# Sixteen cache copies moved from GpSimd in the FFN to ScalarE in the projection and the prompt attention

## The chip, the core and the metric

One NeuronCore of a Trainium2 chip runs the whole kernel as one launch, all in float32. The metric is the device time of that launch in microseconds, lower is better. Three runs of the kernel before took 2691.23, 2691.64 and 2692.23 us.

Names used below: PE is TensorE (PEld its weight loads), ACT is ScalarE, DVE is VectorE, POOL is GpSimd, SP is SyncE. A "q" behind a name (POOLq) is the engine's queue of instructions, which also issues DMAs. SP and ACT issue on hardware DMA queues, POOL on a software one; the 16 DMA engines of the core serve all of them.

## The reference

One decoder layer is computed for a prompt of 2048 rows and for 8 samples of 4 new rows each (width 1024). Cut to what matters:

```
h = rms_norm(x, norm1_g) * (1 + scale1) + shift1        # shift, scale, gate from c @ w_ada + b_ada
q, k, v, u = split(h @ w_in)                             # q, k, v: 8 heads x 64; u: 512 channels
q, k = rms_norm(q, q_gain), rms_norm(k, k_gain)          # per head
o_att = three dilated windows (128,1), (512,4), (2048,16), merged by their softmax weights
y_ssm = S5 state space over u, GELU, GLU
x1 = x + gate1 * (concat(rms_norm(o_att), rms_norm(y_ssm)) @ w_out)
y = x1 + gate2 * ((silu(h2 @ w_gate) * (h2 @ w_up)) @ w_down)
```

For the samples the attention reads the old caches, and the kernel also has to return the caches moved on by four rows:

```
k_all = concatenate([cache_k, k], axis=1)                # (8, 2048 + 4, 8, 64)
k_sample = k_all[:, 4:]                                  # the same for v_sample
```

So each of `k_sample` and `v_sample` is, for each of 8 samples, rows 4 to 2047 of the old cache (2044 rows of 2 KB, 4088 KB, one contiguous piece from HBM to HBM) and then the 4 new rows (8 KB). The first part depends on nothing that the kernel computes.

## The kernel before, in words

The kernel is a row of stages, each with its own block of code for every engine, which the engines walk through in a written order and keep in step with semaphores.

**Projection** (`front_stage`). 17 tiles of rows (16 of 128 rows, one with the 32 sample rows). For a tile, PE makes four column groups (c = 0 to 3: q, k, v, u; 24 matmuls each, line 946) into `p_out_ps`. The order of ACT in tile n is: Square of q and k (line 863, which first waits until q and k of tile n-1 are stored, `d_qk`), copy of the transposed next tile (`turned`, line 818), a root (867), `turned_weights` (828), `norm(n + 2)` (805, 809), `out_v` (835), `out_u` (842). DVE then norms q and k in place (line 1222, `qk_normed`); PE waits for that before column group 0 of tile n+1, which overwrites the bank. POOL multiplies q and k by their gains (`gained`, line 1256), and SP stores v, q, k and u and loads x (lines 737, 739, 740, 754, 669), in this order.
In tiles 1 to 4 PE also does one slice of the modulation's product c @ w_ada after each column group (`pair`, line 930). Its weights come in 1 MB pieces through one buffer `p_ring`, each in two DMAs of 512 KB that SP issues (`load_pair`, line 676) once the slice before is done.
From tile 6 on POOL makes, behind the gain of each tile, one or two of 16 tables of the state space (`table`, lines 1290 to 1295) and stores each (line 1298, 512 KB to `scratch_zc`); a table first waits until the store of the one before has landed. One table is made in tile 6, two in tile 7, one in 8, two in 9 and in 10, one in 11, two in 12, one in 13, two in 14 and in 15. Powers for the tables are made in tile 5 and ahead of the table in tile 11 (`powers`), and `load_octet` issues 8 small loads in tiles 1, 5 and 9.

**State space**, then **prompt attention** (`attention_parts`): 48 blocks of 128 queries (16 for each of the three dilations), each in two half steps i (n = i // 2, quad = i % 2). Per half step PE makes scores (377), DVE the masked maxima (483, 487), ACT the exponentials (444), PE transposes them (388), ACT and DVE copy those to SBUF (437, 470), PE multiplies with v (406). The finished block is turned back (414), copied by DVE into one of four slots of `a_o` (`o_out`, 493) and stored by POOL (line 305). DVE may begin the maxima of block n+4 only when the store of block n has landed, because they write the slot. SP loads q and k of the first 16 blocks three ahead, v four ahead.

**Sample attention** and **merge** (output projection, residual) follow, then the **FFN** (`ffn_parts`): four blocks of 512 rows, each with 11 pairs of hidden columns (line 2728) and the product with w_down (line 2749). SP streams the weights through 8 buffers. POOL (`pool_part`, line 2641 on) waits until the merge has stored its rows, loads the residual rows of a block (2655), issues four of the sixteen cache copies at pairs 1, 4, 6 and 9 of the block (`move`, lines 2646 and 2647: the 4088 KB part and the 8 KB tail), and stores the results (2679). The semaphore `d_m` counts all 32 copies and is waited for once, at the end.

## Time and profile before

| | |
|---|---|
| three runs | 2691.23, 2691.64, 2692.23 us |
| the profiled execution's own time | 2692.48 us |
| its span | 2690.7 us |
| PE busy | 2618.1 us |
| DVE, ACT, POOL busy | 1887.0, 1290.2, 373.6 us |
| 4088 KB copies in FFN | 16, issued from 1316.7 to 2506.6 us, 14.4 us to landing |
| DMA, mean over the span | 176 GB/s |

A row of the profile gives start and duration in microseconds, the engine, the line of kernel.py, the operation, output<-input by the program's names, and in brackets the idle time before it with what ended it. "To landing" is the time from an issue to the completion signal. The stages lie at about 60 to 478 us (projection), 478 to 593 (state space), 593 to 900 (prompt attention), 900 to 1000 (samples), 1000 to 1300 (merge) and 1303 to 2690 (FFN).

### The profile page before, as it was taken

The page shows a single profiled execution, that of the slowest core. Times are in us where ns is not written, and L with a number is a line of the kernel's source. Part 1 is how long each engine was busy: PE and PEld are TensorE (multiplying, and loading weights), DVE is VectorE, ACT ScalarE, POOL GpSimd, SP SyncE. Part 2 cuts the span into 40 slices and gives each one's busy share as a digit, 9 for nine tenths or more (in the row PEclk, how much of TensorE's full clock was granted, in tenths as well). Part 3 has the DMA queues.
Part 4 walks back from the last instruction along what each step waited for, and adds up shares of the span by engine and source line. Part 5 has one row for each costly group of instructions (what it writes and reads, how often), then busy time and mean ns, then how long its engine had stood idle before and what let it go on. Part 6 is the DMA issues. An engine that isn't in the chain of part 4 may idle for free.

```text
span 2690.7 us, 46777 instructions
## 1 busy us (share of the span) xinstructions
PE 2618.1 (97%) x18021; PEld 2251.1 (84%) x18021; DVE 1887.0 (70%) x3500; ACT 1290.2 (48%) x2508; POOL 373.6 (14%) x535
## 2 busy tenths in 40 slices
PE   6999999999999999999899999999999999999998
PEld 3678888777787778778899989999899998999976
DVE  6647887557767558677888568885687867787644
ACT  4212221337889556665555444554445544455432
POOL 2107787430001000000000000000000000000000
PEclk8999999999999989999999999999999999999999
DMA  9663334853333896443855646656456564565521
GB/s 336 199 201 114 120 120 141 282 182 121 123 121 110 338 354 208 154 158 120 264 169 173 219 128 185 181 157 230 131 178 180 168 212 144 169 175 159 168 94 58
DMA packets 340183, 473.93 MB, mean 176 GB/s; under 512 B 31553, under 2 KB 252993, under 8 KB 331378
## 3 DMA queue, kind: packets, MB, share of 16 engines
q1 hardware_dynamic: 320968, 353.78, 40.9%
q0 software_dynamic: 16544, 116.29, 13.0%
q8 instruction: 144, 2.36, 0.4%
q10 hardware_dynamic: 2450, 0.87, 0.1%
q14 instruction: 77, 0.63, 0.1%
HBM read 390.09 MB, written 147.37 MB: 200 GB/s over the span
## 4 chain that ended last, share of the span: by engine, by line
PE 72%; ACT 3%; DVE 2%; issue 1%; DMA 0%; ACTq 0%; SPq 0%; DVEq 0%
PE f_ps L2728 31%; PE f_ps L2749 18%; PE c_ps_w L2165 7%; PE a_o_ps L406 2%; PE a_s_ps L377 2%; PE a_t_ps L388 2%; PE c_ps_glu L2140 2%; PE b_ps_t L1787 1%; ACT a_probs L444 1%; PE a_o_ps L414 1%; PE b_ps_s L1799 1%; PE b_ps_o L1824 1%; PE a_t_ps L357 1%; PE b_ps_p L1809 1%; PE c_ps_mT L2149 0%
## 5 line engine op out<-in xcount | busy, mean ns | idle before, releaser
L2728 PE MATMUL f_ps<-f_x,f_ws 128*128 128x256 f32 (+1 forms) x7392 | 894.8, 284 | 13.1 <-ACT f_us L2856 6.4
L2728 PEld LDWEIGHTS f_ps<-f_x,f_ws 128*128 128x128 f32 x7392 | 893.5, 189 | 14.4 <-issue 10.3
L2749 PE MATMUL f_ps<-f_ws,f_ws 128*128 128x512 f32 x2112 | 483.5, 390 | 0.0
L2749 PEld LDWEIGHTS f_ps<-f_ws,f_ws 128*128 128x128 f32 x2112 | 395.7, 188 | 91.9 <-issue 8.4
L946 PE MATMUL p_out_ps<-p_w,p_hT 128*128 128x512 f32 x1620 | 379.8, 392 | 1.1 <-DVE p_qk L1222 1.1
L946 PEld LDWEIGHTS p_out_ps<-p_w,p_hT 128*128 128x128 f32 x1620 | 300.9, 188 | 73.0 <-issue 11.6
L2910 DVE TENSOR_TENSOR f_ws<-f_raw,f_ws 128x1024 fp32r<-128x1024 f32 x176 | 215.1, 1222 | 189.6 <-ACT f_ws L2841 187.7
L2910 DVE TENSOR_TENSOR f_ws<-raw,f_ws 128x1024 fp32r<-128x1024 f32 x176 | 215.0, 1222 | 181.6 <-ACT f_ws L2841 179.6
L2841 ACT ACTIVATE f_ws<-f_raw 128x1024 fp32r<-128x1024 f32 x176 | 185.8, 1057 | 242.2 <-PE f_ps L2749 139.3
L2841 ACT ACTIVATE f_ws<-raw 128x1024 fp32r<-128x1024 f32 x176 | 185.8, 1057 | 236.2 <-PE f_ps L2749 134.3
L444 ACT ACTIVATE a_probs<-a_probs,a_o 128x256 f32<-128x256 f32 (+1 forms) x384 | 171.1, 451 | 1.6 <-DVE a_o L487 1.6
L2856 ACT ACTIVATE f_us<-f_ps 128x256 f32<-128x256 f32 (+1 forms) x264 | 101.2, 385 | 144.0 <-PE f_ps L2728 141.2
L487 DVE CUSTOM_DVE_ANT_0 a_probs<-a_s_ps,a_mask 128x256 f32<-128x256 f32 (+1 forms) x384 | 117.7, 364 | 60.7 <-issue 58.7
L2165 PE MATMUL c_ps_w<-c_wout_h,c_mT 128*128 128x512 f32 (+1 forms) x544 | 130.8, 397 | 1.8 <-ACT c_mT L2269 1.8
L2165 PEld LDWEIGHTS c_ps_w<-c_wout_h,c_mT 128*128 128x128 f32 (+1 forms) x544 | 98.6, 183 | 27.7 <-ACT c_mT L2269 2.3
L2910 DVE TENSOR_TENSOR f_ws<-f_a,f_ws 128x1024 fp32r<-128x1024 f32 x88 | 107.2, 1218 | 4.7 <-ACT f_ws L2841 4.7
L863 ACT ACTIVATE p_qk<-p_out_ps 128x1024 f32<-128x1024 f32 (+1 forms) x17 | 17.4, 1025 | 172.3 <-PE p_out_ps L946 172.3
L2841 ACT ACTIVATE f_ws<-f_a 128x1024 fp32r<-128x1024 f32 x88 | 92.0, 1045 | 7.3 <-PE f_ps L2728 7.3
L406 PE MATMUL a_o_ps<-a_probsT,a_v 128*64 128x128 f32 x1200 | 86.7, 281 | 0.2 <-DVE a_probsT L470 0.2
L2679 POOL DMA_DIRECT2D out_dram<-f_yp x7 | 5.4, 777 | 576.4 <-DVE f_yp L3006 479.1
L388 PE MATMUL a_t_ps<-ident,a_probs 128*128 128x128 f32 x600 | 83.9, 277 | 0.2 <-ACT a_probsT L437 0.2
L1216 DVE TENSOR_REDUCE p_hss<-p_qk 128x16 f32<-128x1024 f32 (+1 forms) x17 | 20.7, 1219 | 87.7 <-ACT p_qk L863 87.5
(375 smaller groups left out, 3702.7 us busy)
## 6 DMA issues: line engine op xcount, KB each, us to landing
out_dram<-in_cache_k_dram POOLq DMA_DIRECT2D x8, 4088.0 KB, 14.4
out_dram<-in_cache_v_dram POOLq DMA_DIRECT2D x8, 4088.0 KB, 14.4
raw<-in_w_gate_dram SPq DMA_DIRECT2D x88, 256.0 KB, 4.1
raw<-in_w_up_dram SPq DMA_DIRECT2D x88, 256.0 KB, 4.6
f_raw<-in_w_gate_dram SPq DMA_DIRECT2D x88, 256.0 KB, 4.1
f_raw<-in_w_up_dram SPq DMA_DIRECT2D x88, 256.0 KB, 4.6
f_raw<-in_w_down_dram SPq DMA_DIRECT2D x88, 256.0 KB, 3.1
raw<-in_w_down_dram SPq DMA_DIRECT2D x88, 256.0 KB, 3.2
```

The lines of the kernel that those rows point to most:

```text
L377: mm = pe.matmul(bank[:, at:at + blocks * QB], turned_q, keys(kW, half, pair, n, blocks), start=True, stop=True)
L388: mm = pe.transpose(bank[:, c * QB:(c + 1) * QB], pr[:, n % 2, hd, b * QB:(b + 1) * QB], ident[:, :])
L406: mm = pe.matmul(o_ps[n % 2][e * HD:(e + 1) * HD, pair * QB:(pair + 1) * QB], v[:, (n - (blocks - 1 - b)) % 4, hd * HD:(hd + 1) * HD], prT ...
L444: e = act.activation(pr[:, n % 2, hd, 0:w], pr[:, n % 2, hd, 0:w], ACT.Exp, scale=-1.0, bias=o[:, n % ORING, AW + hd:AW + hd + 1], accum_o ...
L487: mx = dve.tensor_tensor_reduce(pr[:, n % 2, hd, 0:w], s_ps[quad][hd % 2][:, at:at + w], mask[n // BLOCKS][:, 2 * QB - w:], -SCALE, 3e38, ...
L946: mm = pe.matmul(out, hT[:, n % 2, a, k, :], w[b][k][:, c * 512:(c + 1) * 512], start=(k == 0 and i == 0), stop=(k == KT - 1 and i == 2))
L2165: mm = pe.matmul(ps_w[0:r, cols], mT[:, a, k, 0:r], w_out(b, k)[:, cols], start=(i == 0 and k == 0), stop=(i == 2 and k == KT - 1))
L2728: mm = pe.matmul(ps[place % 8][:, 0:w], ws[s % SLOTS][:, y, j * 512 + k * 128:j * 512 + (k + 1) * 128], x_half(b, p, z)[:, k], start=(p < ...
L2749: mm = pe.matmul(ps[down_bank(b, h, j)][:, :], ws[(s + 1) % SLOTS][:, y, at + j * 128:at + (j + 1) * 128], ws[s % SLOTS][:, z, at:at + 512 ...
L2841: act.activation(slot_half(s, 0), src, ACT.Copy).then_inc(w_hi, 1)
L2856: act.activation(us[:, j, i, 0:w], ps[pair_bank(b, n, "A", j) % 8][:, 0:w], ACT.Copy).then_inc(copied, 1)
L2910: sub = lambda out, x, y: dve.tensor_tensor(out, x, y, ALU.subtract)
```

## The change

The 4088 KB copies leave POOL's program in the FFN. ACT issues ten of them in the projection, one per tile in tiles 4 to 13, between `norm(n + 2)` and `out_v(n)`, and the other six in the prompt attention at the end of half steps 9, 19, 29, 39, 49 and 59. They are signalled on a semaphore of their own, `caches_moved`. The sixteen 8 KB tails stay on POOL, all at the start of its FFN program ahead of the first load of residual rows. POOL's last waits count both. No copy passes through the chip's memory, before or after; nothing else is changed.

```diff
@@ -464,6 +464,8 @@
                         turned_out(act, move, u)
             if quad == 0 and i >= 4:
                 oT_out((i - 4) // 2)
+            if i % 10 == 9 and i // 10 < len(CACHE_MOVES) - FRONT_MOVES:
+                move_cache(act, t, const, FRONT_MOVES + i // 10)
 
     def dve_part(dve):
         def move(dst, src):
@@ -527,6 +529,16 @@
 
 def bc(ap, shape):
     return ap.broadcast_to(shape)
+
+
+CACHE_MOVES = [(src, out, s) for src, out in (("cache_k", "k_sample"), ("cache_v", "v_sample")) for s in range(NB)]
+FRONT_MOVES = 10
+
+
+def move_cache(eng, t, const, i):
+
+    src, out, s = CACHE_MOVES[i]
+    eng.dma_start(t[out][s, 0:PAST - TS, :], t[src][s, TS:PAST, :]).then_inc(const["caches_moved"], 16)
 
 
 def front_stage(nc, t, const, keep):
@@ -869,6 +881,8 @@
                     turned_weights(n - 1)
                 if n + 2 < LAST:
                     norm(n + 2)
+                if 4 <= n < 4 + FRONT_MOVES:
+                    move_cache(act, t, const, n - 4)
                 if n < LAST:
                     out_v(n)
                     out_u(n)
@@ -2639,12 +2653,10 @@
         return {"load_raw": lambda r: load_raw(sp, r), "first_rows": first_rows, "main": main}
 
     def pool_part(pool):
-        moves = [(src, new, out, s) for src, new, out in (("cache_k", "k_new", "k_sample"), ("cache_v", "v_new", "v_sample")) for s in range(NB)]
-
-        def move(i):
-            src, new, out, s = moves[i]
-            pool.dma_start(t[out][s, 0:PAST - TS, :], t[src][s, TS:PAST, :]).then_inc(d_m, 16)
-            pool.dma_start(t[out][s, PAST - TS:PAST, :], t[new][s * TS:(s + 1) * TS, :]).then_inc(d_m, 16)
+        def move_tails():
+            for new, out in (("k_new", "k_sample"), ("v_new", "v_sample")):
+                for x in range(NB):
+                    pool.dma_start(t[out][x, PAST - TS:PAST, :], t[new][x * TS:(x + 1) * TS, :]).then_inc(d_m, 16)
 
         def load_rows(b, h):
             cols = slice(h * 512, (h + 1) * 512)
@@ -2659,11 +2671,9 @@
 
         all_stored(pool, h2_stored)
         all_stored(pool, x1_stored)
+        move_tails()
         for b in range(FB):
             load_rows(b, 0)
-            for i in range(4):
-                pool.wait_ge(product, 4 * (b * NPAIRS + (1, 4, 6, 9)[i]))
-                move(4 * b + i)
             if b == FB - 1:
                 pool.wait_ge(made, product_end(FB * NPAIRS - 1, PRODUCTS - 1, 1))
                 load_sample_rows(0)
@@ -2679,7 +2689,8 @@
                 pool.dma_start(t["y_prompt"][b * 512:b * 512 + 512, cols].rearrange("(j p) n -> p j n", p=128), yp[:, :, :]).then_inc(d_y, 16)
                 if b == FB - 1:
                     pool.dma_start(t["y_sample"][:, cols], ys[96:128, :]).then_inc(d_y, 16)
-        pool.wait_ge(d_m, 16 * 4 * NB)
+        pool.wait_ge(d_m, 16 * 2 * NB)
+        pool.wait_ge(const["caches_moved"], 16 * len(CACHE_MOVES))
         pool.wait_ge(d_y, 16 * 2 * FB)
 
     def pe_part(pe, merge):
@@ -3213,7 +3224,7 @@
         const.update(ahead_at=at - 2 * A_IN * AW * 4, a_q=M.at("a_q", [128, A_IN, AW], at - 2 * A_IN * AW * 4), a_k=M.at("a_k", [128, A_IN, AW], at - A_IN * AW * 4),
                      q_loaded=[P.sem(f"q_loaded{x}") for x in range(A_IN)], k_loaded=[P.sem(f"k_loaded{x}") for x in range(A_IN)],
                      y_stored=P.sem("y_stored"), tails_stored=P.sem("tails_stored"))
-        const.update(o_stored=P.sem2("o_stored"), h2_stored=P.sem2("h2_stored"), windows_moved=P.sem("windows_moved"),
+        const.update(o_stored=P.sem2("o_stored"), h2_stored=P.sem2("h2_stored"), windows_moved=P.sem("windows_moved"), caches_moved=P.sem("caches_moved"),
                      **{"pool_" + v: P.sem("pool_" + v) for v in ("bias", "gain", "octet", "zero", "table", "att")})
         with ExitStack() as front:
             F = Pool_(nc, front)
```

## Rows read from the trace of the kernel before

**Rows 1.** Part 1 of the page: engine, busy us, share, instructions.

```profile
PE 2618.1 (97%) x18021; PEld 2251.1 (84%) x18021; DVE 1887.0 (70%) x3500; ACT 1290.2 (48%) x2508; POOL 373.6 (14%) x535
```

**Rows 2.** Windows: stretch, length, busy us (count) by engine, clock, DMA share, GB/s.

```profile
190.00:415.00 225.00, 225.00 (x1056) 184.01 (x1055) 175.80 (x234) 47.49 (x81) 165.20 (x213) 1.00 0.35 117
720.00:830.00 110.00, 109.95 (x1060) 91.83 (x1060) 73.51 (x354) 89.84 (x320) 9.18 (x17) 1.00 0.42 129
1376.00:1390.00 14.00, 14.00 (x121) 14.00 (x120) 10.30 (x14) 7.60 (x14) 0.99 (x2) 1.00 0.88 302
1400.00:1414.00 14.00, 14.00 (x120) 14.00 (x120) 11.97 (x15) 7.23 (x11) 0.00 (x0) 1.00 0.53 144
```

**Rows 3.** Chain of waits in order of time: start us, us, what; FFN.

```profile
1303.08 208.96 PE f_ps L2728 x1752
...
1644.47 207.52 PE f_ps L2728 x1752
```

**Rows 4.** DMA of 1376 to 1389 us: busy tenths in 40 slices, then queues.

```profile
DMA  0000099550000099500000999050000699690000
...
q0 software_dynamic: 64, 4.19, 93.2%
q1 hardware_dynamic: 32, 0.02, 0.5%
```

**Rows 5.** Timelines (start us, us, what), then line L676 between 181 and 182 us.

```profile
176.99 0.29 ACT L809 ACTIVATE p_ss<-p_ss,eps 128x1 f32<-128x1 f32 x1
...
187.59 1.07 PE L930 MATMUL p_psX<-p_ring,p_cT 128*32 128x512 f32 x8
...
L676 SPq DMA_DIRECT2D p_ring<-in_w_ada_dram x2: 328/381/434, 181.2 to 181.5; - x2
...
DMA to landing us min/median/max: 4.6/5.1/5.5
```

**Rows 6.** Timeline of ACT and DVE, projection tile 10 and the next.

```profile
319.47 1.03 ACT L863 ACTIVATE p_qk<-p_out_ps 128x1024 f32<-128x1024 f32 x1 [10.28 <-PE p_out_ps L946]
...
323.14 1.22 DVE L1222 TENSOR_TENSOR p_qk<-p_out_ps,p_hss 128x1024 f32<-128x1024 f32 x1
...
323.72 0.30 ACT L809 ACTIVATE p_ss<-p_ss,eps 128x1 f32<-128x1 f32 x1
...
343.34 1.02 ACT L863 ACTIVATE p_qk<-p_out_ps 128x1024 f32<-128x1024 f32 x1 [10.29 <-PE p_out_ps L946]
```

**Rows 7.** Timeline of POOL in the projection; in brackets idle before and releaser.

```profile
267.79 1.05 POOL L1290 TENSOR_TENSOR p_ring<-z_ab 128x512 f32<-128x512 f32 x1 [2.51 <-DMA scratch_zc<-p_ring]
...
275.04 0.75 POOL L1298 DMA_DIRECT2D scratch_zc<-p_ring  x1 [0.30 <-POOL p_ring L1295]
...
300.58 2.38 POOL L1256 TENSOR_TENSOR p_qk<-p_qk,p_gain_qk 128x1024 f32<-128x1024 f32 x1 [11.74 <-DVE p_qk L1222]
...
420.25 2.38 POOL L1256 TENSOR_TENSOR p_qk<-p_qk,p_gain_qk 128x1024 f32<-128x1024 f32 x1 [4.52 <-DVE p_qk L1222]
```

**Rows 8.** Timelines in the prompt attention.

```profile
734.80 0.06 DVE L483 MEMSET a_gate<- 1x1 f32 x1 [1.31 <-DMA scratch_o<-a_o]
...
777.44 0.60 ACT L437 ACTIVATE a_probsT<-a_t_ps 128x512 f32<-128x512 f32 x1
...
779.46 0.54 POOL L305 DMA_DIRECT2D scratch_o<-a_o  x1 [6.26 <-DVE a_o L493]
...
785.88 0.06 DVE L483 MEMSET a_gate<- 1x1 f32 x1
...
787.24 0.69 DVE L470 COPY a_probsT<-a_t_ps 128x512 f32<-128x512 f32 x1
...
790.05 1.09 PE L406 MATMUL a_o_ps<-a_probsT,a_v 128*64 128x128 f32 x16
```

**Rows 9.** One line, L665: duration ns min/median/max, first and last start.

```profile
L665 SPq DMA_DIRECT2D p_raw<-in_w_in_dram x8: 435/2244/6762, 9.5 to 24.5; - x8
```

## The prediction

> **What bounds the kernel now.** I read the busy shares first, then the windows by stage, the chain of waits in order of time, the DMA windows, and last the timelines of single engines. TensorE is busy 97% of the span [rows 1]: 225.00 of 225 us in the projection and 109.95 of 110 us in the second pattern of the prompt attention [rows 2]. In the FFN the chain is a block of L2728 matmuls of 207.5 to 209.0 us, four times, each followed by an L2749 block, and nothing between them [rows 3]. So time is lost only where TensorE is made to wait, and won only where it waits now.
>
> **What is removed from the FFN.** The sixteen 4088 KB copies lie there beside TensorE. In the 14 us that begin with one of them TensorE is busy 14.00 us with 121 matmuls; in a like stretch without one 14.00 us with 120 [rows 2]. The pace is the same. The first block is 1.4 us longer than the second though both have copies [rows 3], and I grant those 1.4 us to the edit: -1.4 us. The bounds are 0 and -6 (four times 1.4). The sixteen tail copies go out in a row ahead of the first `load_rows`: 16 issues of 0.50 us (two take 0.99 us in [rows 2]) make POOL 8 us late for a transfer whose result is wanted some 270 us later. Cost 0.
>
> **What one copy is for the others.** From the issue at 1376.42 the strip shows four bursts, at 1377.6, 1380.5, 1383.5 and 1386.2, and the queue has 64 packets for 4.19 MB: each engine gets four packets of 65 KB, one each 3 us [rows 4]. They fill the engines from 1.2 to 12.9 us after the issue. In that stretch the other busy queue gets 32 packets in all, two per engine [rows 4]: a transfer of many small packets advances by about one packet per engine and burst, and is in effect held until the copy ends. I take this "12 us shutter" for the ACT queue as well. In the FFN it falls on weights with spare buffers. In the new places it falls on transfers that somebody waits for.
>
> **The issue itself.** Sixteen issues on ACT. The trace has no such copy from ACT. Lower bound: 0.5 us, as POOL's [rows 2]. Upper: an L665 issue by SP, behind 9 MB in its queue, took up to 6.8 us [rows 9], and a queue that holds the engine until the data is gone would take 12 us. I take 0.5 us, because a copy is only four packets per engine. In the projection ACT idles over 2 us right behind the new place; in the attention it has 0.4 to 1.4 us after each half step. Cost 0.
>
> **Projection, tile 4.** ACT issues at 176.99 + 0.29 = 177.3, shutter 178.5 to 190.2. The last two 512 KB pieces of w_ada go out at 181.2 and 181.5, land after 4.6 to 5.5 us, that is at 186.7, and TensorE uses them at 187.59 [rows 5]. Behind the shutter about three quarters of their data has still to move, 2 us, and 1.7 us to land: 194.2. TensorE, without an idle moment here, loses **6.6 us** (bounds 0 and 9).
>
> **Projection, tiles 5 to 13.** The cycle of a tile is 343.34 - 319.47 = 23.9 us. ACT's Square begins it; q and k are normed 4.9 us later (323.14 + 1.22), and the copy is issued 4.55 us after the Square (323.72 + 0.30) [rows 6], shutter +5.7 to +17.5. TensorE starts the next tile's q columns 12 us after the Square, so a late Square costs only what exceeds 7.1 us. The next Square waits until q and k of this tile are stored: 3.2 us from the end of POOL's gain (0.1 to the issue, 0.9 for two, 2.1 to land), or +20.5 when the shutter holds them; both are in time.
>
> The weak spot is POOL. It makes the tables z_T (about 9 us each), stores each with 512 KB, and waits for that store before the next: 2.5 us beyond the issue now [rows 7]; and the gain of q, k stands in the same queue. It has 11.7 us to spare at 300.58, then none until 420.25, where it idles 4.5 us [rows 7]; in between (tiles 9 to 13) it has eight tables, one octet load (5 us) and one build of powers (17.6 us). With a shutter in every tile:
> the second table store of tile 7 (275.04) falls into shutter 8 and lands at 290 instead of 278, so table 3 ends at 299; its store loses its last third to shutter 9 and lands at 311, 3 us after POOL would begin table 4. Table 4 is stored at 319 in the open, table 5 at 331, in shutter 10: landed 339 instead of 334. Table 6 is stored at 347, one us before shutter 11: landed 362. Table 7 ends at 370, and only then comes the gain of tile 11, 22 us late: q and k land at 375.6 instead of before 367.25, Square 12 is 8.4 us late, TensorE loses 1.3. Powers and table 8 to 400, gain 12 at 402.3, landed 405.5, Square 13 is 12.9 late: 5.8 lost. Table 9's store at 410 falls into shutter 13 and lands at 424.5, table 10 ends at 434, gain 13 at 436.6, landed 439.8, Square 14 (415.3 + 7.1 = 422.4) is 17.4 late: 10.3 lost. There is no copy after tile 13 and POOL catches up by tile 16 but for some 6 us, of which I charge 3 at the hand-over to the state space (bounds 0 and 6). Sum 1.3 + 5.8 + 10.3 = **17.4**, and **3**. Bounds 0 (every store happens to miss the shutter; at most 28 us of POOL's idle time then absorb the rest) and 35 (all eight stores of tiles 9 to 13 held by some 9 us, less the idle time and the 7.1).
>
> **Prompt attention, six copies.** The output ring has four slots: DVE's first maximum of block n+4 (L483) waits until block n is stored. At the copy of half step 49 ACT is done at 777.44 + 0.60 = 778.0, the store is issued at 779.46, the slot is wanted at 785.88 [rows 8]. Shutter 779.2 to 790.9; the store has about four packets per engine, one per burst: landed 791.9, 6.0 us late. DVE copies at 787.24 to 787.93, and TensorE takes that at 790.05, or its bank 0.4 us earlier [rows 8]: slack 1.7, lost 4.3. By the same working, from the same two rows of each, at half step 39 (store 746.56, wanted 754.07) 3.4, at 29 (713.81, 721.08) 4.0, at 59 (issued 1 us before the copy; the next store is held) 0.7; at 9 and 19 the period is 8.3 us, the store only 3.1 late, the slack 2.9: 0.2 each. Together **12.8** (bounds 3, if the store slips in ahead, and 26, if no slack counts). The q, k, v loads of the same stretch have 15 to 25 us between issue and use and bear a 13 us hold.
>
> **Sum.** 6.6 + 17.4 + 3 + 12.8 - 1.4 = +38.4 us. The profiled execution took 2692.5 us (span 2690.7), 0.8 over the median of 2691.64, so from the median 2691.6 + 38.4 = 2730.
>
> **Rivals.**
> *Hidden (chance 0.13).* The phases of stores and shutters fall kindly. For it: DVE once waited 1.31 us for such a store, slowed by other loads, and TensorE did not stop [rows 2, 8]; DMA is 35% busy in the projection. Against: five of the ten table stores from tile 7 to 13 meet a shutter in my walk, and it takes two in a row to use up POOL's idle time. What remains is the pair of w_ada, or part of it, and a few us: 2694 to 2704.
> *Small packets (0.12).* If the ACT queue cuts the copy by its 2 KB rows, nothing is shut, others are slowed at most twofold: the pair lands about 3 us later (2 lost), a table store 2 us later, inside POOL's idle time, output stores inside the slack; the longer issue costs a few us. 2692 + 2 to 12: 2699.
> The Trainium skill would point there ("DMA: Bandwidth & Descriptors", section "Why a DMA increments its semaphore by 16 and not by 1"): an engine count must divide the slowest dimension, and a descriptor is one run of the last one. With 2044 rows that would be 14 engines with 146 descriptors each. The row on POOL's copy shows 64 packets on 16 engines instead, so the trace speaks against it for POOL; for ACT no row here tells.
> *ACT is held (0.12).* Each issue keeps ACT until the data is gone, 12 us. In the projection ACT has the idle time; in the attention it idles about 2 us of 6.5 to 8.3 per block, so six copies cost some 9 us each in place of the stores' 12.8: 2730 - 13 + 54 = 2771. Decided by whether four packets per engine fill a queue; L665's first issues at 0.4 us say no.
> *The other side (0.04).* The copies do slow the FFN: weights late behind the shutter at the block boundaries, where TensorE waits 13 us in all. If all went (-13) and the front hid everything, 2679 to 2686. Against: [rows 2] shows TensorE at full pace during a copy, and its waits there are for ACT and DVE.
>
> **Numbers.** Forecast (shutter on POOL's tables, w_ada and output stores) 0.59, its own range 2706 to 2760. One execution differs from the next by about 0.2% (5.4 us), the bound for "no change". Faster 0.04; same 0.11 (a third of Hidden and half of Small packets, up to 2697); slower 0.85. The range 2698 to 2768 leaves out the lower ends of the two kind cases and the end of the held one.
>
> **What would show it.** Right: ACT's copy issues of 0.5 us; in the projection a TensorE wait for p_ring of about 6 us in tile 4; POOL waits for scratch_zc of 8 to 12 us and L863 waiting for a DMA around tiles 12 to 14; DVE L483 waiting 3 to 6 us for scratch_o six times; FFN blocks all 207.5 us. Wrong: copy packets of 2 KB; ACT issues of several us; or a POOL that still idles at tile 14. The largest single risk is the cascade of the tables, where a shift of 2 us in a phase changes a term by 10.

## The result, and the profile after

The changed kernel takes 2771.57 us (median of 4 runs, 2771.31 to 2773.39) against 2691.93 us (2691.23 to 2693.57) on the same chip: ratio 1.0296, 95% interval 1.0279 to 1.0314, so 79.6 us more. The forecast was 2730, with 2768 as its upper end: right in sign and in the three waits that it named, but the loss is twice the forecast one.

The first use of a stage's TensorE operation cuts the span into stages. The profiled executions have spans of 2690.7 and 2769.5 us.

| stage, from first use to first use | before, us | after, us | difference |
|---|---|---|---|
| projection and state space, to the first a_s_ps | 598.0 | 630.5 | +32.5 |
| prompt attention, to the first b_ps_t | 302.0 | 349.2 | +47.2 |
| sample attention, to the first c_ps_w | 110.9 | 108.8 | -2.1 |
| the rest: output, FFN | 1679.8 | 1681.0 | +1.2 |

TensorE's busy time on the page answers [rows 1], with 17 us more; the windows answer [rows 2]. The last line but one is the whole prompt attention.

```profile
PE 2635.5 (95%) x18021; PEld 2263.3 (82%) x18021; DVE 1875.3 (68%) x3500; ACT 1291.1 (47%) x2508; POOL 360.6 (13%) x519
```

```profile
190.00:448.00 258.00, 239.65 (x1104) 193.91 (x1104) 163.89 (x242) 50.15 (x85) 157.33 (x210) 0.96 0.76 258
630.00:980.00 350.00, 307.57 (x2882) 240.42 (x2881) 216.97 (x1019) 254.18 (x907) 30.83 (x55) 0.94 0.55 185
1400.00:1414.00 14.00, 14.00 (x121) 14.00 (x120) 11.97 (x16) 7.92 (x13) 0.00 (x0) 1.00 0.53 141
```

The same stage of the kernel before:

```profile
598.00:900.00 302.00, 293.02 (x2877) 231.99 (x2877) 216.46 (x1017) 253.77 (x907) 30.82 (x55) 1.00 0.41 130
```

Read the two attention rows together. Outside its busy time TensorE has 42.4 us after and 9.0 before: 33.4 us more idle. And the same matmuls (2882 and 2877 records) were busy 307.6 us in place of 293.0, with a mean granted clock of 0.94 in place of 1.00: 14.6 us more. 33.4 + 14.6 = 48.0 is the stage's loss (47.2 from first use to first use; the windows end up to 0.8 us apart from these).

The chain in the FFN, to set beside [rows 3]. The first block is 1.1 us longer than it was and the second the same, without the copies beside them:

```profile
1380.57 210.08 PE f_ps L2739 x1752
...
1723.09 207.56 PE f_ps L2739 x1752
```

What was waited for, first in the projection and state space (60 to 625 us), then in the prompt attention; columns: total us, times, longest.

```profile
ACT p_qk L875 <- DMA out_dram<-p_qk: 74.7, 5, 21.9
POOL p_ring L1304 <- DMA scratch_zc<-p_ring: 61.2, 11, 16.1
PE p_psX L944 <- DMA p_ring<-in_w_ada_dram: 9.7, 4, 8.2
...
DVE a_gate L485 <- DMA scratch_o<-a_o: 51.1, 6, 11.4
```

All three waits that the prediction named are there, each longer than it had them: up to 8.2 us for w_ada (it said about 6), 16.1 for a table store (8 to 12), 11.4 at the gate (3 to 6). The ScalarE issues are as it had them: 0.52 us each, and a copy lands 15 to 20 us later. This is the one line that issues them:

```profile
L541 ACTq DMA_DIRECT2D out_dram<-in_cache_k_dram x8: 518/519/625, 178.2 to 374.1; - x8
L541 ACTq DMA_DIRECT2D out_dram<-in_cache_v_dram x8: 518/518/560, 398.2 to 879.3; - x8
...
DMA to landing us min/median/max: 14.9/16.5/19.6
```

One copy in the attention, that of half step 39, in the DMA strip of 795 to 816 us (it answers [rows 4]):

```profile
DMA  9802699997995008973009996019994322869976
...
q10 hardware_dynamic: 80, 4.19, 50.7%
q1 hardware_dynamic: 639, 2.14, 38.3%
q0 software_dynamic: 155, 0.53, 6.6%
```

4.19 MB in 80 packets: the 64 large ones of [rows 4] and 16 small ones. It is the shutter again, on ScalarE's queue, but two other queues are at work inside it (q1, SyncE's loads of 2.14 MB, and q0, GpSimd's store), and the bursts come later and last longer than in the FFN. What the store behind it (line L305) and VectorE's gate (L485) made of it answers [rows 8]; the bracket is the idle time before and what ended it:

```profile
797.55 0.54 POOL L305 DMA_DIRECT2D scratch_o<-a_o  x1 [6.48 <-DVE a_o L495]
804.35 0.54 POOL L305 DMA_DIRECT2D scratch_o<-a_o  x1 [6.26 <-DVE a_o L495]
```

```profile
801.33 0.06 DVE L485 MEMSET a_gate<- 1x1 f32 x1
...
815.48 0.06 DVE L485 MEMSET a_gate<- 1x1 f32 x1 [11.43 <-DMA scratch_o<-a_o]
```

That store took 17.8 us from issue to landing. The six held ones took 14.1, 14.0, 15.1, 17.8, 15.6 and 14.2 us; the same six in the kernel before took 2.3, 2.9, 3.2, 7.3, 2.8 and 2.3 (all 48 there took 2.3 to 7.5). So each took 10.5 to 12.8 us more than its own time, 11.7 in the mean. Each of the 96 gates can be set beside its own in the kernel before. The distance between the two kernels is 32.56 us up to the first held store and then grows in six steps only, at the gates that waited:

| copy at half step | 9 | 19 | 29 | 39 | 49 | 59 |
|---|---|---|---|---|---|---|
| wait at the gate, us | 6.26 | 6.15 | 8.91 | 11.43 | 9.52 | 8.85 |
| lost for good, us | 5.6 | 5.1 | 7.7 | 10.2 | 10.3 | 8.3 |
| forecast, us | 0.2 | 0.2 | 4.0 | 3.4 | 4.3 | 0.7 |

The loss is nearly the wait. That looks as if there were no slack at all; the windows around the wait at half step 29 say otherwise:

```profile
765.00:770.00 5.00, 3.44 (x35) 2.73 (x33) 0.00 (x0) 1.05 (x2) 0.00 (x0) 1.00 0.90 299
770.00:775.00 5.00, 1.04 (x4) 0.71 (x5) 2.44 (x19) 1.67 (x9) 0.00 (x0) 0.68 1.04 327
775.00:780.00 5.00, 5.00 (x39) 3.82 (x40) 2.34 (x10) 2.49 (x10) 0.54 (x1) 0.64 0.52 154
780.00:785.00 5.00, 5.00 (x46) 4.04 (x43) 3.42 (x19) 4.38 (x17) 0.25 (x1) 1.00 0.41 142
...
815.00:820.00 5.00, 2.94 (x12) 2.07 (x13) 4.52 (x24) 2.97 (x13) 0.12 (x1) 0.50 0.58 157
```

TensorE idles 5.5 us of the 8.9 that VectorE waits, so there is slack. It then takes up its work at a mean granted clock of 0.64, matmuls of L406 that took 1.09 us a group take 1.98, and only after 780 it is back at 1.00. The last row is the same moment behind the gate of half step 39.

In the projection ScalarE's Square begins every tile (L875, it answers [rows 6]). Before, a tile takes 23.9 us from tile 6 on. After (excerpt: tiles 5, 11, 12, 14, 16):

```profile
211.51 1.03 ACT L875 ACTIVATE p_qk<-p_out_ps 128x1024 f32<-128x1024 f32 x1 [22.00 <-PE p_out_ps L960]
...
366.59 1.02 ACT L875 ACTIVATE p_qk<-p_out_ps 128x1024 f32<-128x1024 f32 x1 [21.86 <-DMA out_dram<-p_qk]
393.91 1.03 ACT L875 ACTIVATE p_qk<-p_out_ps 128x1024 f32<-128x1024 f32 x1 [14.37 <-DMA out_dram<-p_qk]
...
445.08 1.03 ACT L875 ACTIVATE p_qk<-p_out_ps 128x1024 f32<-128x1024 f32 x1 [13.80 <-DMA out_dram<-p_qk]
...
497.09 1.02 ACT L875 ACTIVATE p_qk<-p_out_ps 32x1024 f32<-32x1024 f32 x1 [4.88 <-PE p_out_ps L960]
```

The steps between Squares, less those of the kernel before: tile 5 +10.5, tile 8 +0.5, 9 -0.5, 11 +11.6, 12 +3.4, 13 +0.4, 14 +2.8, 15 -2.6, 16 +5.9 us; the others 0.3 at most. Behind tile 11 stands GpSimd, held twice in a row (it answers [rows 7]):

```profile
328.75 1.05 POOL L1304 TENSOR_TENSOR p_ring<-z_ab 128x512 f32<-128x512 f32 x1 [7.78 <-DMA scratch_zc<-p_ring]
...
353.05 1.05 POOL L1304 TENSOR_TENSOR p_ring<-z_ab 128x512 f32<-128x512 f32 x1 [16.11 <-DMA scratch_zc<-p_ring]
```

And behind tile 5 the pair of w_ada, which TensorE has 9.5 us after 187.59 [rows 5], and then at half pace (1.94 us for the group that took 1.07):

```profile
197.08 1.94 PE L944 MATMUL p_psX<-p_ring,p_cT 128*32 128x512 f32 x8 [8.21 <-DMA p_ring<-in_w_ada_dram]
```

### The profile page after: what moved, and what is told of

Read it like the earlier page. It is cut to its first block, busy times and chain, and to the rows that moved or that the text cites. A ratio compares the mean times of both kernels' runs of the same rounds, so it can differ in the third digit from the quotient of the medians.

```text
span 2769.5 us, 46777 instructions
## 1 busy us (share of the span) xinstructions
PE 2635.5 (95%) x18021; PEld 2263.3 (82%) x18021; DVE 1875.3 (68%) x3500; ACT 1291.1 (47%) x2508; POOL 360.6 (13%) x519
## 4 chain that ended last, share of the span: by engine, by line
PE 66%; DMA 4%; DVE 3%; ACT 2%; issue 2%; ACTq 0%; DVEq 0%; SPq 0%
PE f_ps L2739 31%; PE f_ps L2760 17%; PE c_ps_w L2179 6%; DMA scratch_o<-a_o 3%; PE c_ps_glu L2154 2%; PE a_o_ps L406 2%; PE a_t_ps L388 1%; PE b_ps_t L1801 1%; PE a_s_ps L377 1%; ACT a_probs L444 1%; PE b_ps_o L1838 1%; PE b_ps_s L1813 1%; PE a_o_ps L414 1%; DVE a_probs L489 1%; PE b_ps_p L1823 1%
## 5 line engine op out<-in xcount | busy, mean ns | idle before, releaser
L2739 PEld LDWEIGHTS f_ps<-f_x,f_ws 128*128 128x128 f32 x7392 | 894.3, 189 | 14.6 <-issue 10.5
L875 ACT ACTIVATE p_qk<-p_out_ps 128x1024 f32<-128x1024 f32 (+1 forms) x17 | 17.4, 1024 | 203.3 <-PE p_out_ps L960 128.6
L388 PEld LDWEIGHTS a_t_ps<-ident,a_probs 128*128 128x128 f32 x600 | 68.3, 145 | 40.1 <-DVE a_probsT L472 19.7
## 6 DMA issues: line engine op xcount, KB each, us to landing
out_dram<-in_cache_k_dram ACTq DMA_DIRECT2D x8, 4088.0 KB, 16.1
```

The costliest lines, as they stand in the source:

```text
L388: mm = pe.transpose(bank[:, c * QB:(c + 1) * QB], pr[:, n % 2, hd, b * QB:(b + 1) * QB], ident[:, :])
L2739: mm = pe.matmul(ps[place % 8][:, 0:w], ws[s % SLOTS][:, y, j * 512 + k * 128:j * 512 + (k + 1) * 128], x_half(b, p, z)[:, k], start=(p < ...
```

## The experiments

All times are differences of medians to the kernel before on the same chip. Copies that a version doesn't issue from ScalarE stay with GpSimd in the FFN, as before; only the last version leaves them out. The edits are cut to the lines that matter.

**The two halves of the change.** One has only the ten copies of the projection; its edit stands here. The other has only the six of the attention: IN_TILE is empty and IN_STEP maps the half steps 9 to 59 to copies 10 to 15.

```diff
-FRONT_MOVES = 10
+IN_TILE = {4: 0, 5: 1, 6: 2, 7: 3, 8: 4, 9: 5, 10: 6, 11: 7, 12: 8, 13: 9}
+IN_STEP = {}
-                if 4 <= n < 4 + FRONT_MOVES:
-                    move_cache(act, t, const, n - 4)
+                if n in IN_TILE:
+                    move_cache(act, t, const, IN_TILE[n])
```

> Ten copies on ScalarE in projection tiles 4 to 13 as in the changed kernel; the other six stay on GpSimd in the FFN. Shutter theory with two separate victims (SP's and POOL's transfers in the projection, output slots in the attention): the loss of the projection alone, 32 us, so 2692 + 32 = 2724 (2718 to 2730), and no DVE wait for scratch_o above 2 us. Rival (the copies still under way or the late projection harm the attention too, the losses interact): 2735 or more here, with a smaller rest in the attention-only kernel.

> Only the six copies of the prompt attention are on ScalarE, ten stay on GpSimd in the FFN. Shutter theory: the loss of the attention alone, 47 us, 2739 (2732 to 2745), DVE L483 waiting about 50 us for scratch_o in six places. Rival (interaction): 2725 or less.

Projection only: 2725.07 us, +33.7 (ratio 1.0124, 1.0109 to 1.0139). Attention only: 2738.22 us, +46.8 (1.0173, 1.0158 to 1.0188), with gate waits as in the changed kernel (51.4 us, six times, longest 11.4). Together +80.5, the whole change is +79.6. Both halves lie in their expected ranges; they add, and neither was hidden by the other.

**A fifth slot for the output ring.** The gate waits for the store of four blocks ago; with five slots for that of five. Six attention copies, as in the half before. To make room the edit also moves the buffers beside the ring and has one of the masks made later (not shown).

```diff
-    ORING = 4
+    ORING = 5
-                dve.wait_ge(o_stored[n % 2], 16 * ((n - ORING) // 2 + 1))
+                dve.wait_ge(o_stored[(n - ORING) % 4], 16 * ((n - ORING) // 4 + 1))
```

> As the attention-only kernel, but a_o has five slots instead of four, so that DVE wants a slot one block (6.5 to 8.3 us) later. Theory (the waits for the store of a slot are the whole loss, 8.5 us each): six waits of 0 to 3 us stay, 2692 + 3 to 15. Rivals: the loss comes from v, q, k loads held by the copies, or from ScalarE's place in the order: then the time stays at 2735 to 2740.

2710.05 us, +18.7 (1.0068, 1.0053 to 1.0083). The store was the larger wait: 28 of 46.8 us go with the slot. But +3 to +15 is missed, and the chain of waits shows what came next. The gate still waited 5.3 us in two places, and TensorE now stopped four times ahead of the product with v: 4.2 us in two stops that the profile puts to v loads, and 9.0 us in two more for which it names no releaser. The v loads on the chain:

```profile
793.09 17.36 DMA a_v<-out_dram
...
821.48 18.22 DMA a_v<-out_dram
```

The forecast had let the q, k and v loads "bear a 13 us hold". These two took 17 and 18 us from issue to landing.

**The same copies one half step later,** at half steps 10, 20 to 60.

```diff
-IN_STEP = {9: 10, 19: 11, 29: 12, 39: 13, 49: 14, 59: 15}
+IN_STEP = {10: 10, 20: 11, 30: 12, 40: 13, 50: 14, 60: 15}
```

> As the attention-only kernel, but each copy is issued one half step later (steps 10, 20, ... 60 instead of 9, 19, ... 59). The store of the block before goes out 1.5 to 2.5 us ahead of the copy and escapes; the next store comes 4 to 6 us after the copy, not 1.5 to 2.4. Theory (the slot is free about 16.5 us after the copy's issue, whoever is held): the waits shrink by 3 to 4 us each, from 8.5 to about 5, and the time to 2692 + 25 to 33. Rival (any held store costs the same, phase has no part): 2739.

2725.45 us, +34.0 (1.0124, 1.0108 to 1.0141); gate waits 39.6 us, seven times, longest 8.6. That is 1 us above the expected 25 to 33, and below the 2739 of the rival by which phase has no part: this shift is worth 13 us of 47 and is no cure. Other phases weren't run.

**One copy by itself,** at half step 39, where the forecast had 3.4 us.

```diff
+IN_TILE = {}
+IN_STEP = {39: 13}
```

> One copy by ScalarE, at half step 39 of the prompt attention, fifteen with GpSimd in the feed-forward. Theory (the held store lands some 18 us after its issue; TensorE idles for the lateness less 2 to 3 us of slack and then runs about 2 us longer at a lower granted clock): the gate waits 10 to 12 us once, before + 9 to 11, about 2702. Rival, the forecast's working (landed 12.4 us after the issue, slack 1.7): + 3.4. Rival, six copies together load the engines and each alone is milder: + 5 to 7.

2704.86 us, +12.5 (1.0044, 1.0029 to 1.0059), above the expected 9 to 11; in its trace the distance to the kernel before grows by 10.0 us at this gate and nowhere else in the attention. The store took 18.0 us to land. The gate and the window:

```profile
765.59 0.06 DVE L485 MEMSET a_gate<- 1x1 f32 x1 [11.63 <-DMA scratch_o<-a_o]
```

```profile
760.00:770.00 10.00, 2.82 (x12) 1.94 (x13) 4.41 (x24) 2.85 (x11) 0.01 (x1) 0.59 0.60 205
770.00:780.00 10.00, 10.00 (x88) 8.28 (x88) 6.56 (x30) 7.98 (x28) 1.07 (x2) 0.90 0.34 122
```

A single copy, with no other near it, costs what it cost among six (10.2). The working of the forecast fails at this step, and not for want of counting how copies add.

**Which copies of the projection cost what.** Five versions, told by the tiles in which ScalarE issues a copy.

```diff
+IN_TILE = {4: 0, 5: 1, 6: 2, 7: 3, 8: 4}
+IN_TILE = {9: 0, 10: 1, 11: 2, 12: 3, 13: 4}
+IN_TILE = {6: 0, 7: 1, 8: 2, 9: 3, 10: 4, 11: 5, 12: 6, 13: 7}
+IN_TILE = {4: 0, 5: 1}
+IN_TILE = {6: 2, 7: 3, 8: 4}
```

> Only five of the sixteen copies are issued by ScalarE, after the Square of projection tiles 4 to 8; the other eleven stay with GpSimd in the feed-forward. Theory (each copy holds the smaller transfers behind it; the cost is what those delay): the ring pair waits for a w_ada load under the first copies once or twice, as in the changed kernel's trace where the Square of tile 5 came 10.5 us later, and the table stores held by the copies of tiles 7 and 8 cost little, since the wait of the Square on the table's sums only begins at tile 10 or 11. Before + 9 to 14 us: about 2703. Rival, the cost is the same for every copy (33.7 us for ten, so 3.4 each): before + 17, about 2708. Rival, the cost is all in the chain of table stores: before + 0 to 3.

> The other half: five copies by ScalarE after the Square of projection tiles 9 to 13, eleven with GpSimd in the feed-forward. Theory: each copy holds one table store of GpSimd by 6 to 16 us, and the Square that waits for the stored sums starts later by most of it; no weight load of the ring pair is due there. With the ten copies this part cost about 22 us (33.7 less the 10 to 11 of tile 5). GpSimd comes to tile 9 without the lateness that the copies of tiles 7 and 8 gave it, so something less: before + 14 to 22 us, about 2710. Rival, same cost for every copy: + 17, not told apart by the time, but then the waits on the stored sums would not carry it. Rival, the cascade needs the early copies (the slack is eaten first): before + 0 to 8.

> As the version with ten copies in the projection (+ 33.7 us), but without those of tiles 4 and 5, which were in front of the last w_ada loads; eight copies in tiles 6 to 13, eight with GpSimd in the feed-forward. Theory: the Square of tile 5 no longer waits (10.5 to 11 us), the chain of table stores and stored q and k stays: before + 21 to 25 us, about 2715. Rival, the time goes by the number of copies: 8 of 10, + 27. Rival, what is gained at tile 5 is lost again later, since GpSimd meets the same copies: + 33.

> Two copies by ScalarE, in projection tiles 4 and 5, fourteen with GpSimd in the feed-forward. Theory: they hold the last w_ada loads and nothing else that is waited for, since GpSimd's first table comes after them: the Square of tile 5 is 10.5 us late and every later one by as much and no more: before + 10 to 12, about 2703. Rival, the same cost for each copy (33.7 / 10): before + 7. Rival, the forecast's working (the held pair lands 2 us after the copy): before + 6.6.

> Three copies by ScalarE, in projection tiles 6 to 8, thirteen with GpSimd in the feed-forward. Theory (late tables cost without any wait for a store: they push GpSimd's arithmetic under VectorE's, both run slower, and the transpose of the last tile waits for VectorE): Square 8 about 1 us late, Squares 9 to 13 on time, and 4 to 7 us lost between tiles 13 and 16; before + 5 to 8, about 2698. Rival, late tables are harmless as long as no Square waits for a store: before + 0 to 2. Rival, the same cost for each copy: before + 10.

| tiles with a copy | time, us | difference | ratio, 95% interval |
|---|---|---|---|
| 4 to 8 | 2708.69 | +17.5 | 1.0062, 1.0046 to 1.0078 |
| 9 to 13 | 2714.96 | +23.8 | 1.0084, 1.0069 to 1.0099 |
| 6 to 13 | 2718.59 | +26.3 | 1.0096, 1.0081 to 1.0111 |
| 4 and 5 | 2704.08 | +11.7 | 1.0042, 1.0026 to 1.0059 |
| 6 to 8 | 2697.72 | +5.3 | 1.0018, 1.0007 to 1.0029 |

The first was missed: 17.5 for 9 to 14. The second and the third came out above their ranges of 14 to 22 and 21 to 25. The rival by which every copy costs the same gives 17 for five copies and 27 for eight, near the first and the third. The trace of the first showed 5 us lost between tiles 15 and 16, eight tiles after its last copy. Hence the last two versions, for which that rival gives 7 and 10: they measured 11.7 and 5.3, both in their own ranges, so the place counts and not the number. Tiles 4 and 5 cost the w_ada pair and nothing else (every Square from tile 6 on keeps its 23.9 us).

The +5.3 is less sure than the rest. Its seven runs spread from 2692.81 to 2702.00 us, three of them within 2 us of the kernel before, and the profiled one (2701.43) is near their upper end. That 11.7 + 5.3 = 17.0 comes so near 17.5 is partly luck. In this trace tiles 6 to 8 make two Squares late by 1 us or less, and yet the steps of the last tiles lose 5.5 us (tile 14 1.4, tile 16 4.1). Timelines of the version with tiles 6 to 8, around the Square of tile 14, first VectorE's, then GpSimd's:

```profile
415.11 1.54 DVE L1034 TENSOR_TENSOR z_t<-keep_pw,z_cJ 128x288 f32<-128x288 f32 x1
416.68 1.20 DVE L1035 TENSOR_TENSOR z_cm<-z_t 128x288 f32<-128x288 f32 x1
...
420.56 0.43 DVE L1036 TENSOR_TENSOR z_cmJ<-z_t 128x256 f32<-128x256 f32 x1
```

```profile
414.95 1.38 POOL L1308 TENSOR_TENSOR p_ring<-p_ring 128x512 f32<-128x512 f32 x1
416.30 1.27 POOL L1309 TENSOR_TENSOR p_ring<-z_ab 128x512 f32<-128x512 f32 x1
...
420.54 0.75 POOL L1314 DMA_DIRECT2D scratch_zc<-p_ring  x1 [0.30 <-POOL p_ring L1311]
```

The kernel before has the same stretching at this place, but the store that ends it goes out at 414.99, 5.5 us earlier; VectorE's rows there:

```profile
413.57 1.43 DVE L1019 TENSOR_TENSOR z_cm<-z_t 128x288 f32<-128x288 f32 x1
415.04 0.42 DVE L1018 TENSOR_TENSOR z_t<-keep_pw,z_cJ 128x256 f32<-128x256 f32 x1
```

An operation of some 0.4 us takes 1.2 to 1.5 while GpSimd computes, and its own time again from the moment GpSimd issues its store. So a table that runs late stretches VectorE's work later on: from the Square of tile 13 to the attention VectorE is busy 133.3 us, 126.8 before, and the last tile's h is late (TensorE waited 3.0 us for p_h, 0.6 before). That this is where the 5 us go is argued from these rows and not tested by a run of its own. It would be paid once, by tables late for whatever reason: tile 16's step is longer by 5.2 us with copies in tiles 4 to 8, by 6.1 with 9 to 13 and by 5.1 with all ten. That is most of why the two parts sum to 41 for a whole of 33.7.

That one of the two engines waits is in these rows. The page "SBUF — State Buffer" of the Trainium skill, section "SBUF: two separate sides", says why: VectorE and GpSimd share a pair of ports as an exclusive lock, taken for the whole instruction, when VectorE has two SBUF inputs and GpSimd's operation reads SBUF. The trace agrees: these operations, with two inputs, last until a GpSimd instruction of 1.1 to 1.4 us has ended (the one begun at 416.68 ends at 417.88, GpSimd's of 416.30 at 417.57).

**Two table buffers.** GpSimd builds into one while the other is stored, each table by two DMAs of half the bytes (ten copies in the projection).

```diff
-                pool.wait_ge(d_zt, 16 * v)
+                pool.wait_ge(d_zt[v % 2], 32 * (v // 2))
-        tab = ring[:, 0].rearrange("p (a g k) -> p a g k", a=2, g=UG)
+        tabs = [[ring[:, 0, 0:512], ring[:, 0, 512:1024]], [ring[:, 1, 512:1024], mod[:, :]]]
```

> The ten copies of the projection stay with ScalarE (six with GpSimd in the feed-forward), and GpSimd builds its tables in two buffers by turns, each table stored by two DMAs of half the bytes, so that it need not wait for the store just issued before it builds the next. Theory: GpSimd's waits for scratch_zc (61 us in the changed kernel) shrink to few us, the Squares of tiles 10 to 14 no longer wait for the stored sums, and of the +33.7 us only the 10.5 us of tile 5 stays: before + 9 to 16, about 2703. Rival, the Square waits for the landing of the last store itself (16 us after issue whatever the number of buffers): about 5 to 10 us stay on top, before + 20. Rival, the wait is not the table's but other transfers held by the copies: no change against the version with one buffer, before + 33.

2717.81 us, +26.6 (1.0103, 1.0086 to 1.0120) for an expected 9 to 16. The waits went as said:

```profile
ACT p_qk L879 <- DMA out_dram<-p_qk: 21.6, 2, 10.8
...
POOL p_ring L1311 <- DMA scratch_zc<-p_mod: 3.8, 1, 3.8
```

GpSimd's 62 us of waits are 3.8, and of the Squares that waited for a store two are left, each late by under 1 us. The time didn't follow. Beside the 11.5 us of tile 5, the steps of tiles 14, 15 and 16 lose 5.5, 2.3 and 4.2 us: TensorE waits 3.8 us for VectorE's z_wJ, and 5.4 us for its h ahead of the last tile, and the clock falls, which at the same tiles of the kernel before is 1.00:

```profile
404.00:433.00 29.00, 25.15 (x111) 20.29 (x109) 27.24 (x31) 5.09 (x9) 20.25 (x17) 0.94 0.76 262
...
460.00:489.00 29.00, 26.53 (x121) 21.30 (x121) 18.89 (x21) 3.96 (x8) 19.75 (x18) 0.89 0.42 135
```

VectorE is busy 27.2 of 29 us in the first row, but 27.5 of 29 at the like place before (392 to 421), so that row alone tells nothing. Its busy time up to the attention does: 413.8 us here, 397.2 before, with the same 723 instructions. Freed of its waits, GpSimd computes against VectorE more. How much of the 12 us comes of that, and how much of twice as many store issues, no run tells apart.

**Short packets.** Each copy as two DMAs over half of the columns, so no run of memory exceeds 1 KB.

```diff
+    for c in (slice(0, AW // 2), slice(AW // 2, AW)):
+        eng.dma_start(t[out][s, 0:PAST - TS, c], t[src][s, TS:PAST, c]).then_inc(const["caches_moved"], 16)
```

> All sixteen copies where the changed kernel has them, but each as two DMAs over the left and the right half of the columns, so that no run of memory is longer than 1 KB and the 65 KB packets cannot form. Theory (a small transfer is held because each packet of the copy in front of it on a DMA engine occupies that engine for about 3 us): with short packets other queues get their turn soon, the stores and loads land within 3 to 6 us, the waits for scratch_o and scratch_zc go, and the time is before + 0 to 15 us, about 2700. Rival, the bytes in flight hold the others whatever the packets: as the changed kernel, + 80, about 2771. Rival, short packets cost the engines or ScalarE more (thousands of them per copy): the copies last much longer or ScalarE's queue is held, + 30 and up to more than the changed kernel; the landing times and ScalarE's issue time in the trace tell which.

2736.29 us, +44.0 (1.0163, 1.0148 to 1.0178): 35 us less than the change, and above the expected 0 to 15. Queues for 646 to 668 us, the first copy of the attention:

```profile
q10 hardware_dynamic: 4116, 4.19, 56.9%
q1 hardware_dynamic: 1162, 2.11, 28.3%
q0 software_dynamic: 160, 0.54, 6.3%
```

The same 4.19 MB now go in 4116 packets, and the store behind them lands after 6.9 us where it took 14.1. No gate waits for a store in the whole attention, and GpSimd's longest wait for a table is 5.6 us for 16.1. So it is the large packet that holds the others, not the bytes. The rest is in part the other rival's: the issue now costs ScalarE 0.8 to 15.1 us for each DMA and 3.3 to 16.0 for the two of a copy. Behind the longest the distance to the kernel before grows by 16 us at one gate.

```profile
766.59 15.14 ACTq L544 DMA_DIRECT2D out_dram<-in_cache_v_dram  x1
781.77 0.51 ACT L444 ACTIVATE a_probs<-a_probs,a_o 128x256 f32<-128x256 f32 x1 [15.25 <-issue]
```

The Trainium skill ("DMA: Bandwidth & Descriptors", section "Queues, rings and completion order") has each DMA engine go round its queues one whole packet at a time. The counts agree with it: beside a copy's four large packets per engine the other queue moved two of its own per engine [rows 4], and beside thousands of small ones the held store lands 7 us sooner. No row shows single turns.

**Quarters.** Each copy as four DMAs of 1022 KB, one large packet per engine each, spread over the tile (5 to 14) or over every second half step; then the attention's 24 of them alone, with five output slots.

```diff
+    src, out, s = CACHE_MOVES[i // 4]
+    a = (PAST - TS) // 4 * (i % 4)
+    eng.dma_start(t[out][s, a:b, :], t[src][s, TS + a:TS + b, :]).then_inc(const["caches_moved"], 16)
+            if i % 2 == 1 and 7 <= i < 7 + 48:
+                move_cache(act, t, const, 40 + (i - 7) // 2)
```

> All sixteen copies are issued by ScalarE, each cut in four along its rows (64 DMAs of 1022 KB): four in each of the projection tiles 5 to 14, spread over the tile, and 24 at every second half step of the prompt attention. Theory: a held transfer waits for what of the large copy is still ahead of it; with a quarter per issue that is one packet on each DMA engine, about 3 us in place of 12 to 17, which the store, the table and the loads of before bear: the waits for scratch_zc and scratch_o are gone and the time is before - 3 to + 8 us, about 2694. Rival, the cost goes with the bytes (shared bandwidth): as the whole change, + 80, about 2771. Rival, the cost goes with the number of DMAs that ScalarE issues (64 of 0.55 us in place of 16): before + 20 to 35.

> Only the attention: six copies cut in four along their rows, 24 DMAs by ScalarE at every second half step, with the a_o ring of five slots; ten copies stay with GpSimd in the feed-forward. With quarters and four slots the attention lasted 10.6 us longer than before (5.4 us of waits for stores, 8.2 us for loads of v). Theory (the held store and the held v load are the two waits, each by the queue of packets in front): the store's wait goes with the fifth slot and the v loads' part stays: before + 4 to 8 us, about 2698. Rival, the bytes of the copies slow every load alike: no change by the slot, + 10 to 12. Rival, nothing is left: + 0 to 2.

All in quarters: 2719.48 us, +28.3 (1.0105, 1.0090 to 1.0121), 51 us better than the change and outside my -3 to +8. The attention lost 10.6 us, the projection 15.8. With the ring of five, attention only: 2704.37 us, +12.1 (1.0044, 1.0029 to 1.0059), attention +10.4: the slot brought nothing here, against what I expected, for the 5.4 us that the gates waited in the first of the two lay within the slack. The +12.1 misses the expected 4 to 8 and is what the rival said by which the bytes slow every load alike (+10 to 12). What is left is v:

```profile
PE a_o_ps L410 <- DMA a_v<-out_dram: 7.5, 4, 2.3
```

Four waits of up to 2.3 us, and 3.6 us more busy time at a clock of 0.99. In the projection, at one copy per tile still, tables and stored q and k came late as before (GpSimd waited 44.9 us in all, a Square had up to 15.5 us of idle time ahead of it where 10.3 is usual). For all sixteen in quarters the rival that counts ScalarE's issues said +20 to 35, and +28.3 lies in it. In the attention the waits for v and the clock account for the loss, 7.5 + 3.6 of 10.4 us; in the projection nothing here tells the issues from the late tables. Whether eighths would help wasn't tried.

**What there is to win.** No copies at all.

> Leaves out all sixteen copies of the old caches (the tails are still copied), so that nobody issues them: the floor of what moving them can bring. Theory (the copies were hidden under the feed-forward's matmuls but for the weight loads that they held, and the stages from c on took 0.8 to 1.3 us less in the changed kernel): before - 0.5 to - 2 us, about 2690. Rival, the 68 MB cost more in the feed-forward than the chain of waits shows: before - 5 or more.

2692.75 us (10 runs) against 2692.25 (13 runs), ratio 1.0000, 0.9990 to 1.0009. The expected gain of 0.5 to 2 us doesn't show, and is smaller than the interval. In the kernel before the sixteen copies are free to within 0.1%, so no new place for them can win more than that.

## Why the prediction was right or wrong

**FFN, -1.4 us.** Slightly too hopeful. The first block is 210.08 us without copies where it was 208.96 with them, so it isn't the copies that made it longer than the second. The two later stages together gave back 0.9 us, and leaving the copies out brings nothing, against "The other side" too.

**Issue on ScalarE, 0.** Right: 0.52 us each, and large packets. This refutes the rivals "Small packets" and "ACT is held"; the short-packet version shows both as they would have been, 6.9 us to land and 15 us held. "ACT is held" had put the time at 2771, which is what was measured, 2771.57, by a mechanism that didn't occur: a number alone would have chosen the wrong one.

**Tile 4, 6.6 us.** Mechanism right, 10.5 measured. The pair landed at 196.9 (forecast 194.2), TensorE waited 8.2 us and then ran at half the clock (granted 0.50 from 197 to 199 us).

**Tables, 17.4 and 3 us.** The steps of tiles 11 to 14 add up to 18.2, those of 15 and 16 to 3.3: as forecast, in other tiles. I had table 7 as the first that makes a Square late, tile 12; it was tile 11, by 11.6 us at once, since GpSimd waited 16.1 us for one store. That the sums agree is partly luck: VectorE's stretching beside GpSimd, which I didn't have, is in them.

**Attention, 12.8 us for 47.2.** This is the step that failed, 34 of the 41 us by which the forecast was short. "The store has about four packets per engine, one per burst: landed 791.9", 12.4 us after its issue. They landed after 14.0 to 17.8. The landings are those of a store that does not move with the bursts: each took its own time of the kernel before, 2.3 to 7.3 us, and 11.7 us in the mean on top, the length that I had for the shutter itself. I took the end of the copy for nearly the end of the store, where it is nearer to its start. The stretch from which I took the shutter would have said so: SyncE's queue moved 32 packets in its 13 us [rows 4] and 3327 in the 7 us behind it. The four weight loads of 256 KB issued there, 2.0 to 5.0 us behind the copy, took 13.1 to 14.6 us to land (from the kernel before):

```profile
L2565 SPq DMA_DIRECT2D raw<-in_w_gate_dram x2: 368/368/368, 1378.4 to 1380.9; - x2
...
DMA to landing us min/median/max: 13.1/13.9/14.6
```

A fuller stretch adds to it. Half step 39 has the longest hold, and there the store takes 7.3 us even without a copy; in the attention the others move 2.7 MB in 21 us, and the copy itself lands after 16.1 to 19.6 us where the FFN's took 14.4.

My six waits at the gate come to 25 us, 51.1 were measured: 26 us. The six landings are 16 us later in sum than forecast; about half of the other 10 is half step 59, where I had the store slip in ahead of the copy, and the gate waited 8.9 us. "Slack 1.7" or 2.9 was too little: TensorE's idle time grew by 33.4 of 51.1 us, 2.95 of slack each, 5 us to the good. And a term was missing, the granted clock after each stop: 14.6 us. 26 - 5 + 15 = 36, near the 34.

**Bounds and chances.** The attention's upper bound, "26, if no slack counts", was no bound: it took the lateness as known. The range ended at 2768, which is the sum of my own upper bounds, 9 + 35 + 6 + 26 = 76 us, and the outcome lay 4 us beyond. The attention's 26 was no more than the 25 us of waits that I had reckoned.

## What to carry to other kernels

Here a contiguous copy of 4088 KB from HBM to HBM moved in four large packets per engine, and a 264 KB store of another queue issued just behind it took 14 to 18 us in place of 2 to 7. So put such copies where the transfers beside them have more than that to spare, here in the FFN, and measure first what leaving them out would bring: here nothing.

Take the length of such a hold from the landing of transfers that were held, not from the end of the copy, and count the transfer's own time on top; charge it to every transfer that is due in it (with the first wait gone the next held one appears), and add to each stop of TensorE what the lower clock costs afterwards.

## What the runs showed of the hardware beyond that

- After stops of 5.5 and 7.6 us TensorE resumed at a granted clock of 0.64 and 0.50 in the 5 us windows shown, the latter the lower of its two levels (1.2 GHz of 2.4). Six stops came with 14.6 us of slower matmuls.
- The same bytes in 1 KB runs took 4116 packets for 80 and let others through, but the two issues of a copy occupied ScalarE for 3.3 to 16.0 us where the one large one took 0.52.
- VectorE's tensor_tensor of 128x256 takes 0.42 us alone and 1.2 to 1.5, once 3.1, while GpSimd computes, so a transfer that makes GpSimd late may slow VectorE with no wait for a DMA in any list.
